# Modulation rows of the second layer made in the dense feed-forward stage, gate rows in the merge stage, packed tables

### Which function is being tuned?

```python
c_act = jax.nn.silu(c)
for layer in range(2):
    mod = c_act @ w_ada[layer] + b_ada[layer]          # w_ada[layer]: 1024 x 6144
    sh1, sc1, gt1, sh2, sc2, gt2 = split(mod, 6)
    h = RMSNorm(x) * g_mix[layer] * (1 + sc1) + sh1
    x = x + gt1 * mixers(h)                            # three mixers, merged by sigmoid gates of h, then w_o
    h = RMSNorm(x) * g_ffn[layer] * (1 + sc2) + sh2
    x = x + gt2 * (dense_swiglu(h) if layer == 0 else moe_top2_of_8(h))
return RMSNorm(x) * g_final
```

### What was edited?

Layer 1's twelve groups are issued in the dense feed-forward stage of layer 0, two to each block of 512 columns. Their rows are kept on one partition each, stored to a tensor in device memory, and loaded back broadcast where layer 1 had loaded its bias rows. Layer 0's groups for pieces 2 and 5 move between the blocks of the merge stage. During the dense stage the slab ring has two more slots. The taps, the narrow projections and the GLA bias come as one packed table per layer, laid out on the host before the launch, which also removes the transposes `cols`; the tables of layer 1 are loaded late in the dense stage, and at launch the rows are loaded ahead of the small tables.

```diff
@@ schedule()
     for l in range(DEPTH):
-        mod_groups(s, l, (0, 1))
-        s.add(("cols", l))
+        if l == 0:
+            mod_groups(s, l, (0, 1))
...
-                    if lev < 5:
+                    if l == 0 and lev < 5:
                         mod_group(s, l, *LEVEL_MODS[lev - 1])
...
-        mod_groups(s, l, (2, 5))
-        s.add(*[("yT", l, g, t) for g in range(2) for t in range(NT)])
         for g in range(3):
             for hf in range(2):
+                i = 2 * g + hf
                 s.group([("mg", l, g, k, hf) for k in range(2)], [("mg", l, g, hf, t) for t in range(NT)])
+                if i == 0:
+                    s.add(*[("yT", l, y, t) for y in range(2) for t in range(NT)])
+                if l == 0 and 0 < i <= len(MERGE_MODS):
+                    s.add(("modr", l, *MERGE_MODS[i - 1]))
                 s.group([("br", l, g, hf)], [("br", l, g, hf, t) for t in range(NT)])
+                if l == 0 and i < len(MERGE_MODS):
+                    mod_group(s, l, *MERGE_MODS[i])
...
@@ TensorE, dense feed-forward stage
                     for f in range(len(widths) + 1):
                         if f < len(widths):
                             up("w1", f)
+                            mod_products(l + 1, f, 0, "ffn")
                         if f > 0:
                             turn(f - 1)
                         if f < len(widths):
+                            mod_rows(l + 1, f, 0, "ffn")
                             up("w3", f)
+                            mod_products(l + 1, f, 1, "ffn")
                         if f > 0:
                             down(f - 1)
+                        if f < len(widths):
+                            mod_rows(l + 1, f, 1, "ffn")
@@ SyncE, slab queue
-                if n >= RING:
-                    sp.wait_ge(S(lows_by[n - RING][0]), lows_by[n - RING][1])
-                sp.dma_start(ring[:, n % RING, 0:kt, 0:width],
+                if BEFORE[n] is not None:
+                    sp.wait_ge(S(lows_by[BEFORE[n]][0]), lows_by[BEFORE[n]][1])
+                elif SLOT[n] >= RING:
+                    sp.wait_ge(S("h_ready"), 2 * NT)
+                sp.dma_start(mslot(SLOT[n])[:, 0:kt, 0:width],
@@ ScalarE
+            def mod_source(l, piece):
+                if l == 0:
+                    return b_ada[0:1, piece * D:(piece + 1) * D]
+                act.wait_ge(S(f"mods_stored{piece}"), 16)
+                return mods[piece:piece + 1, :]
+            def row_loads(l):
+                load("rows_landed", grow[l], g_mix[l:l + 1, :].broadcast_to([P, D]))
+                for s in range(2):
+                    load("rows_landed", mod[:, s, :], mod_source(l, s).broadcast_to([P, D]))
             def small_loads(l):
...
+                small(packed[:], pack[l])
                 small(wgla[:], w_gla2[l])
...
+                    for i in range(6):
+                        load("bias_rows_landed", mod_row(i), b_ada[1:2, i * D:(i + 1) * D])
                     for f in range(len(widths) + 1):
+                        if f == 3:
+                            small_loads(1)
+                        if f == 4:
+                            row_loads(1)
...
                         if f > 0:
                             gT_copy(f - 1)
+                            act.wait_ge(S("mod_row_ready"), f)
+                            load(f"mods_stored{f - 1}", mods[f - 1:f, :], mod_row(f - 1))
@@ VectorE, dense feed-forward stage
+                    def mod_half(f, hf):
+                        key = ("ffn", "modr", l + 1, f, hf)
+                        b = job(key)
+                        row = mod_row(f)
+                        p = 32 * (f % 4)
+                        chain(tt(row[:, hf * 512:(hf + 1) * 512], b[p:p + 1, :], row[:, hf * 512:(hf + 1) * 512], ALU.add))
+                        fr(key)
+                        if hf == 1:
+                            v.sem_inc(S("mod_row_ready"), 1)
                     for f, wd in enumerate(widths):
+                        take_part(l + 1, f, 0, "ffn")
                         if f > 0:
                             g_low(f - 1)
+                        mod_half(f, 0)
...
+                        take_part(l + 1, f, 1, "ffn")
+                        mod_half(f, 1)
                     g_low(len(widths) - 1)
+                    v.wait_ge(S("rows_landed"), 2 * 48)
+                    gain(grow[1])
```

More of the change, by code:

```diff
@@ L31 @@
 RING = 4
+EXTRA = 2
 SPLITS = 3
@@ L89, in down, with mod_group @@
             self.slabs.append((key, shape, ("down_done", self.downs)))
-def mod_group(s, l, piece, hf):
-    s.group([("ada", l, k, piece * D + hf * W512) for k in range(2)], [("mod", l, piece, hf)])
+def mod_group(s, l, piece, hf, *where):
+    s.group([("ada", l, k, piece * D + hf * W512) for k in range(2)], [where + ("mod", l, piece, hf)])
 def mod_groups(s, l, pieces):
@@ L169, in schedule @@
                             (4, widths[f]))
+                    mod_group(s, l + 1, f, 0, "ffn")
                 if f > 0:
@@ L172, in schedule, with place_slabs @@
                 if f < len(widths):
+                    s.add(("ffn", "modr", l + 1, f, 0))
                     s.group([("w3", k, f) for k in range(2)], [("ffn", l, "w3", f, t) for t in range(NT)],
                             (4, widths[f]))
+                    mod_group(s, l + 1, f, 1, "ffn")
                 if f > 0:
                     s.down([("w2", f - 1, hf) for hf in range(2)], (widths[f - 1] // P, W512))
-    return s
+                if f < len(widths):
+                    s.add(("ffn", "modr", l + 1, f, 1))
+    return s
+def place_slabs(slabs):
+    dense = [n for n, (key, _, _) in enumerate(slabs) if key[0] in ("w1", "w2", "w3")]
+    wide = range(dense[0], dense[-1] + 1)
+    free = list(range(RING))
+    extras = list(range(RING, RING + EXTRA))
+    slot, uses, before, last = [], [], [], {}
+    for n in range(len(slabs)):
+        if n == wide.start + RING:
+            free = extras + free
+        if n == wide.stop:
+            free = [i for i in free if i < RING]
+        i = free.pop(0)
+        free.append(i)
+        slot.append(i)
+        before.append(last.get(i))
+        uses.append(sum(1 for j in slot if j == i))
+        last[i] = n
+    return slot, uses, before
 def place_jobs(jobs):
@@ L204, in low_makers @@
     return out, {"low_pool": made}, w
-SMALLS = 19 * 16
+SMALLS = 10 * 16
 LEVELS = 6
+MERGE_MODS = [(2, 0), (2, 1), (5, 0), (5, 1)]
 LEVEL_MODS = [(3, 0), (3, 1), (4, 0), (4, 1)]
@@ L285, in hybrid_kernel @@
         sum32 = sb("sum32", [P, P])
-        bglar = sb("bglar", [2, P])
-        cols = sb("cols", [P, 66])
-        wsm = sb("wsm", [P, KD, 40])
+        packed = sb("packed", [P, KD * 40 + 66])
+        wsm = packed[:, 0:KD * 40].rearrange("p (k n) -> p k n", n=40)
+        cols = packed[:, KD * 40:KD * 40 + 66]
         wsm2 = sb("wsm2", [P, 2, KD, 40], F32R)
@@ L349, in hybrid_kernel @@
         wT = flat(8 * SEQ, NT * 512).rearrange("p (t n) -> p t n", t=NT)
-        convr = work[0:4, lt_at:lt_at + 2048]
         kbg, kend = XB, LB
@@ L358, in hybrid_kernel, with mod_row @@
         gTs = small_T[0:16, :]
-        grow = LB.rearrange("p t n -> p (t n)")
+        grow = [LB.rearrange("p t n -> p (t n)"), late[:, 3 * D:4 * D]]
+        def mod_row(i):
+            return late[32 * (i % 4):32 * (i % 4) + 1, (1 + i // 4) * D:(2 + i // 4) * D]
+        mods = nc.dram_tensor("mod_rows", (6, D), F32, kind="Internal").ap()
         bmg = [b.rearrange("p t n -> p (t n)") for b in (XB, Dm, DT)]
@@ L431, in hybrid_kernel @@
         NW = len(weights)
+        SLOT, USES, BEFORE = place_slabs(plan.slabs)
         JOB = {k: i for i, k in enumerate(order)}
@@ L731, in _, with mod_products @@
             parts = [0]
-            def mod_products(l, piece, hf):
-                o = begin(("mod", l, piece, hf))
+            def mod_products(l, piece, hf, *where):
+                o = begin(where + ("mod", l, piece, hf))
                 for si in range(2):
@@ L746, in mod_products, with mod_rows @@
                 end(ins)
-            def mod_rows(l, piece, hf):
+            def mod_rows(l, piece, hf, *where):
                 parts[0] += 1
                 pe.wait_ge(S("part_ready"), parts[0])
-                o = begin(("modr", l, piece, hf))
+                o = begin(where + ("modr", l, piece, hf))
                 end(mm(o[:], sum32[:], part[:, (parts[0] - 1) % 2, :], True, True))
@@ L774, in _ @@
             for l in range(DEPTH):
[L775 to L780, removed]
+                if l == 0:
+                    mod_pieces(l, (0, 1))
                 def make_hT(which):
@@ L979, in turn_y @@
                         transposes(("yT", l, g, t), lambda i: ysrc[g][:, t, i * P:(i + 1) * P])
-                turn_y(0)
-                turn_y(1)
                 for g in range(3):
                     for hf in range(2):
+                        i = 2 * g + hf
```

(82 more changed lines are left out.)

25 lines of the change are left out of this document (12 added, 13 removed).

### What did one profiled run look like?

How to read it: one execution, slowest core, us unless ns; L and a number is a source line. 1 busy time by engine, 2 the same in 40 slices (tenths; PEclk the granted TensorE clock), 3 DMA queues, 4 the chain that set the end, 5 groups by cost and what they waited for, 6 DMA issues and landing times.

```text
span 2197.7 us, 25597 instructions
## 1 busy us (share of the span) xinstructions
PE 1972.2 (90%) x10151; PEld 1614.0 (73%) x10151; DVE 1395.7 (64%) x1304; ACT 1136.6 (52%) x957; POOL 565.8 (26%) x200
## 2 busy tenths in 40 slices
PE   4889879969995789988987999999999999999993
PEld 0787757848883588775866888888888888888882
DVE  1568482550001567564446888888888888888884
ACT  2442314433431352314425777777777777777773
POOL 4334408847872344505840000000000000000000
PEclk9889999979998799999986999999999999999997
DMA  8326327535557424608635999999999999999991
GB/s 278 122 77 230 134 97 279 194 102 167 179 163 235 136 96 154 211 20 288 206 119 188 376 354 380 348 379 353 378 365 361 380 350 376 355 382 349 377 375 70
DMA packets 153047, 548.39 MB, mean 250 GB/s; under 512 B 18588, under 2 KB 21448, under 8 KB 109912
## 3 DMA queue, kind: packets, MB, share of 16 engines
q1 hardware_dynamic: 137136, 527.47, 65.1%
q10 hardware_dynamic: 15208, 17.11, 2.4%
q0 software_dynamic: 576, 2.10, 0.3%
HBM read 541.39 MB, written 5.24 MB: 249 GB/s over the span
## 4 chain that ended last, share of the span: by engine, by line
PE 79%; DVE 12%; ACTq 3%; issue 2%; ACT 2%; DMA 1%; POOL 1%; DVEq 0%; POOLq 0%
PE bank L660 76%; DVE work L1558 5%; ACTq L1197 2%; PE bank L664 2%; DVE work L1653 1%; DMA brt<-in_b_router_dram 1%; POOL wsplit L612 1%; DVE scal L1558 1%; DVE work L1568 0%; ACT wsplit L1158 0%; DVE scal L1756 0%; DVE xs L1558 0%; DVE hT L1558 0%; DVE mod L1562 0%; DVE st L1920 0%
## 5 line engine op out<-in xcount | busy, mean ns | idle before, releaser
L660 PE MATMUL bank<-wsplit,hT 128*128 128x512 f32 (+1 forms) x4320 | 1010.0, 391 | 2.9 <-DVEq L1605 2.1
L660 PEld LDWEIGHTS bank<-wsplit,hT 128*128 128x128 f32 x4320 | 801.8, 189 | 172.9 <-issue 5.0
L612 POOL TENSOR_TENSOR wsplit<-ring,wsplit 128x2048 fp32r<-128x2048 f32 (+1 forms) x120 | 546.1, 4570 | 574.8 <-ACT wsplit L1158 574.7
L660 PE MATMUL bank<-wsplit,act 128*128 128x512 f32 x2088 | 496.3, 395 | 8.3 <-DVEq L1605 6.2
L2097 DVE TENSOR_TENSOR wsplit<-ring,wsplit 128x2048 fp32r<-128x2048 f32 x192 | 439.1, 2292 | 90.3 <-ACT wsplit L1462 89.8
L660 PEld LDWEIGHTS bank<-wsplit,act 128*128 128x128 f32 x2088 | 393.3, 189 | 96.9 <-DVEq L1605 7.3
L1462 ACT ACTIVATE wsplit<-ring 128x2048 fp32r<-128x2048 f32 x192 | 368.3, 1919 | 149.8 <-PE bank L660 149.5
L2097 DVE TENSOR_TENSOR wsplit<-work,wsplit 128x2048 fp32r<-128x2048 f32 x144 | 330.0, 2291 | 50.5 <-ACT wsplit L1462 50.3
L1158 ACT ACTIVATE wsplit<-ring 128x2048 fp32r<-128x2048 f32 (+1 forms) x120 | 223.7, 1871 | 264.0 <-PE bank L660 167.6
L1462 ACT ACTIVATE wsplit<-work 128x2048 fp32r<-128x2048 f32 x144 | 276.2, 1919 | 104.8 <-PE bank L660 104.7
L625 POOL DMA_INDIRECT work<-expert_rows,row_no x4 | 4.1, 1035 | 1007.8 <-issue 1007.8
(11 more groups left out here) (240 smaller groups left out, 1004.7 us busy)
## 6 DMA issues: line engine op xcount, KB each, us to landing
ring<-in_w_e_dram SPq DMA_DIRECT2D x192, 1024.0 KB, 5.5
work<-in_w_e_dram SPq DMA_DIRECT2D x144, 1024.0 KB, 5.8
ring<-in_w_ada_dram SPq DMA_DIRECT2D x48, 1024.0 KB, 7.0
ring<-in_w_in_dram SPq DMA_DIRECT2D x40, 1024.0 KB, 8.4
ring<-in_w_d_dram SPq DMA_DIRECT2D x30, 1024.0 KB, 5.1
ring<-in_w_mg_dram SPq DMA_DIRECT2D x24, 1024.0 KB, 5.1
ring<-in_w_br_dram SPq DMA_DIRECT2D x12, 1024.0 KB, 5.0
ring<-in_w_o_dram SPq DMA_DIRECT2D x8, 1024.0 KB, 5.0
```

Of the source, the lines that this page charges most:

```text
L612: pool.tensor_tensor(w[:, 1], ring[:, n % RING, 0:kt, 0:width], w[:, 0].bitcast(F32), ALU.subtract) \
L660: return pe.matmul(o, a, b, start=start, stop=stop, skip_group_check=True, **kw)
```

### What were the times without the change?

| | us |
|---|---|
| median of 3 runs | 2201.82 (2198.02 to 2204.18) |
| the profiled execution | 2199.47 |
| its span in the trace | 2197.7 |
| TensorE busy | 1972.2 (90%) |
| VectorE busy | 1395.7 (64%) |
| ScalarE busy | 1136.6 (52%) |
| GpSimd busy | 565.8 (26%) |

### What was expected?

The prediction took layer 0's dense feed-forward stage as bound by TensorE, with VectorE sharing layer 1's path. Its terms, 44 + 4 - 39 - 12 - 13 - 20 = -36 us, gave 2166 us, range 2146 to 2184 us.

### Did it help?

Change in run time: +0.26%.

The changed kernel takes 2206.74 us (median of 20 runs, 2204.94 to 2220.61) beside 2201.85 us for the kernel before (20 runs on the same chips). The ratio is 1.0026 with a 95% interval of 1.0017 to 1.0035: 4.9 us more, where 36 us less had been forecast.

The account below looks back on a forecast made before the run.

Parts of the forecast that it names:

- The groups add 44 us to the dense feed-forward stage: Layer 0's dense feed-forward stage: twelve moved modulation groups, 3.7 us each for products and sum over parts, add about 44 us.
- their traffic up to 5 us: Dense feed-forward stage: the moved groups' 24 MB fit beside the other weights, costing up to 5 us; the sum enters 4.
- The queue holds with the two extra slots: Weight queue in the dense feed-forward stage: with two extra slots, 24 MB fit beside the other weights, costing up to 5 us.
- the strongest other way: Dense stage: slots held by slabs awaiting splits leave 64 us of transfer uncovered, about 2226 us; slower by over 0.3%: 0.05.
- The boundary to layer 1 gives 39 us: From x ready to hT usable in layer 1: only norm and transposes remain, 13.9 instead of 52.9 us, 39 us less.
- The start gives 12 us: Kernel start: half of about 25 us of TensorE's wait goes, as eight modulation weight slabs are still awaited; 12 us less.
- TensorE's waits ahead of the merge give 13 us: Ahead of the merge stages: gate products with hT fill TensorE's remaining wait before sums over parts, 13 us less.
- layer 1's eight groups another 20 us: Layer 1's levels and merge: 30 us of TensorE work leaves; two thirds counted, as VectorE shares the path, 20 us less.
- the prediction's division of the 62.7 us: TensorE's waits before sums over parts: about 25 us at the boundary, 25 at the start, 13 ahead of the merge stages.

### Why was the prediction wrong?

Main cause of the outcome: in the changed kernel GpSimd's splits of weight slabs run beside VectorE's norm, solve and gating, and single VectorE operations with two SBUF inputs last there until a split beside them ends. Three pieces of the change brought them together. Layer 0's gate rows and all of layer 1's rows no longer stand as unsplit slabs ahead of the merge's weights, so the merge's first splits fell on the gating. ScalarE no longer counts unsplit slabs when it prepares two slabs ahead, so splits came earlier in layer 0's solve. And VectorE began layer 0's first norm at 42 us instead of 57 us, while the first two splits ran. VectorE's busy time rose from 1395.7 to 1442.5 us. With GpSimd's splits cut to 16 columns in both kernels (most of the low-part correction is left out), VectorE is busy 1294.5 us before and 1293.8 us after, and the same change makes the kernel 44.7 us faster (2181.05 to 2136.36 us) instead of 4.9 us slower (2201.85 to 2206.74 us). On this behaviour the Trainium skill, "SBUF — State Buffer", section "SBUF: two separate sides", says that GpSimd and VectorE share one port pair, an exclusive lock held for a whole instruction, which concerns VectorE operations with two SBUF inputs against a GpSimd operation that reads SBUF. The trace agrees: a form with both inputs in SBUF went from 692 to 2090 ns, one with an input in PSUM stayed at 692 ns, and single operations took up to 5.5 us beside splits of 4.6 to 5.4 us; one of 128x8 elements, 0.17 us otherwise, took 4.42 us and ended at 128.08 us, with the split beside it (128.05 us).

- **The groups add 44 us to the dense feed-forward stage, and their traffic up to 5 us: right.** The stage grew by 40.6 us, from 190.6 to 231.2 us. The moved products take 23.1 us there and the sums over parts 13.0 us, so a group costs 3.0 us and not the 3.7 us taken from the mean over the whole kernel (the granted clock is 0.99 in this stage and was 0.66 in the boundary, where four of the groups ran before). TensorE's idle time in the stage grew by 2.8 us, from 1.7 to 4.5 us.
- **The queue holds with the two extra slots: right, and the strongest other way didn't come.** The prediction's way to a slower kernel was that the weight queue, held up by slabs that wait for their split, leaves 64 us of transfer uncovered. But TensorE was busy 226.4 of 231 us of the stage, with the DMA engines at 0.74 and 265 GB/s.
- **The boundary to layer 1 gives 39 us: right.** From x to hT (the transposed normalised rows) it fell from 52.9 to 16.5 us, 36.4 us; the residual ahead of it gave 2.8 us back, one of its updates taking 3.46 us instead of 0.70 us beside a split.
- **The start gives 12 us: half.** hT of layer 0 came 6.7 us earlier; with the splits cut it came 12.2 us earlier. The rows and slabs came early enough, but two operations of the norm took 5.4 us each beside GpSimd's first two splits. With GpSimd held until the norm was written they took 1.3 us and the kernel took 2199.94 us, 6.8 us less.
- **TensorE's waits ahead of the merge give 13 us, and layer 1's eight groups another 20 us: this is the step that failed.** The waits ahead of the sums over parts did go (62.7 to 2.1 us), and TensorE's work did leave layer 1's mixers and merge (21.5 us less busy). But both were counted as gains with VectorE's part of the path taken as fixed. Layer 1's mixers and merge got 13.7 us more idle time of TensorE and became only 7.8 us shorter. Gating and merge of layer 0 took 9.3 us more, and the stretch from hT to the gating 9.4 us more. With the splits cut, the same stages give -30.6 us in layer 1 (TensorE busy 23.7 us less, idle 7.0 us less), and -5.6 and +0.5 us in layer 0. A smaller slip is the prediction's division of the 62.7 us into 25 us at the boundary, 25 us at the start and 13 us ahead of the merges: the trace of the kernel before has 28.7, 16.2 and 17.8 us.

Filling the wait of TensorE could not be had for nothing. With the splits held until gating was over, gating ended 16 us earlier in layer 0, and the first branch product began at 349.60 us instead of 349.21 us; the kernel took 2203.61 us. With layer 0's four gate-row groups alone put back ahead of the merge, its gating and merge took 129.2 us, as before the change, against 138.1 us; the kernel's 2201.78 us has an interval too wide to call the 5 us.

The size of the balance stays partly open. The cut of the splits takes away the collisions and also the waits for the splits; in the chain of waits these are 13.9 us before and 9.3 us after, but what stands behind them when they go wasn't measured. In the stretch ahead of layer 0's gating, 1.8 of the 9.4 us are ScalarE's, which makes one more high part on the path; ScalarE's new order of high parts wasn't put back alone, so that it brought these 9.4 us is read from the trace and the kernels, not from a run. TensorE's own time also grew where it waited more: for the same 551 products of layer 0's gating and merge it was busy 122.7 us instead of 119.8 us, at a mean granted clock of 0.94 instead of 0.96 (119.7 us at 0.99 with the splits cut). From 336 to 348 us, where it was busy for 3.9 of 12 us, the granted clock was 0.53, near the lower of its two levels (1.2 GHz).

### What carries over to other kernels?

When work that only one engine does is moved, or the order in which an engine prepares its work is changed, look at what stood behind it in the queue: that work moves forward, and it may land beside an engine that it slows. Before counting a wait of the busiest engine as a gain, lay the other engines' timelines over the stretch, and ask which of VectorE's operations there have two SBUF inputs while GpSimd runs. A removal of 36 us at a boundary and an addition of 41 us in a stage at full TensorE use make no gain; here the outcome hung on whether the rest of the moved work shortened its stages. Split a total of waits by stage before it is entered in a sum.

### What did the runs show of the hardware?

- A GpSimd pass over 128x2048 (4.6 us) stretched a VectorE operation of 0.69 to 1.24 us with two SBUF inputs to as much as 4.9 to 5.5 us, about the length of one split, and one of 0.17 us (128x8) to 4.42 us: the loss goes by the split's length, not by the operation's size. In the back-to-back stretch GpSimd's three splits took 16.18 us, 5.4 us each, beside 9.20 us for two with VectorE not gating (4.6 us each).
- The kernel before already paid for this: with the splits cut, VectorE was busy 101 us less (1395.7 to 1294.5 us) and the kernel took 21.6 us less.
- TensorE ran the column-packed products in the dense feed-forward stage with hardly a wait (idle 4.5 of 231.2 us) while the DMA engines were at 0.74: with the 24 MB of modulation slabs the mean was 265 GB/s, against 171 GB/s before.
